# A retrieval decoder on one core: TensorE's share of the last expert sums is interleaved, and u dots are spread around the low-rank mean squares

**Profile.** How to read it: one execution, slowest core, us unless ns; L and a number is a source line. 1 busy time by engine, 2 the same in 40 slices (tenths; PEclk the granted TensorE clock), 3 DMA queues, 4 the chain that set the end, 5 groups by cost and what they waited for, 6 DMA issues and landing times.

```text
span 1978.7 us, 11143 instructions
## 1 busy us (share of the span) xinstructions
PE 984.6 (50%) x2670; PEld 483.3 (24%) x2670; DVE 1495.1 (76%) x2788; ACT 239.4 (12%) x531; POOL 974.5 (49%) x1028
## 2 busy tenths in 40 slices
PE   7598924474586067262769048374569100000650
PEld 4253512233242033131334024133234000000220
DVE  1032597998879956788879876699869989998448
ACT  1131101112020011012011001012102010000100
POOL 0000035656445635555546654465545557776664
PEclk9798967686788579585889569677779655555785
DMA  9793589999999999999999999999997889999997
GB/s 322 210 332 137 191 302 395 407 408 378 402 402 332 376 350 400 404 407 409 373 402 342 337 348 397 402 407 409 374 405 268 320 326 410 410 410 387 342 343 294
DMA packets 230607, 705.96 MB, mean 357 GB/s; under 512 B 18289, under 2 KB 38769, under 8 KB 230547
## 3 DMA queue, kind: packets, MB, share of 16 engines
q0 software_dynamic: 147456, 536.94, 70.8%
q1 hardware_dynamic: 83091, 168.35, 23.3%
HBM read 702.00 MB, written 3.21 MB: 356 GB/s over the span
## 4 chain that ended last, share of the span: by engine, by line
DVE 49%; DMA 27%; PE 15%; issue 6%; POOL 1%; ACT 1%; DVEq 1%; SPq 0%
DVE acc L660 19%; DMA rows<-peer_u,index 17%; DVE rows L650 14%; PE proj L1102 9%; DMA rows<-peer_v,index 5%; DMA weights<-w_in 4%; PE psT L1299 1%; POOL rows L444 1%; PE proj L1124 1%; PE psO L1299 1%; DVE topi L973 1%; DVE topi L966 1%; DVE gates L1019 1%; DVE gates L1017 1%; DVE gates L1020 1%
## 5 line engine op out<-in xcount | busy, mean ns | idle before, releaser
L444 POOL DMA_INDIRECT rows<-peer_u,index x512 | 481.1, 940 | 627.1 <-DVE rows L650 316.3
L650 DVE SCALAR_TENSOR_TENSOR rows<-rows,acc 128x1024 f32<-128x1024 f32 x512 | 611.4, 1217 | 94.4 <-DMA rows<-peer_u,index 87.3
L444 POOL DMA_INDIRECT rows<-peer_v,index x512 | 493.2, 963 | 359.4 <-DVE acc L660 230.7
L660 DVE SCALAR_TENSOR_TENSOR acc<-rows,coef,acc 128x1024 f32<-128x1024 f32 x376 | 484.3, 1288 | 124.7 <-DMA rows<-peer_v,index 86.5
L1102 PE MATMUL proj<-weights,hT 128*128 128x512 f32 (+2 forms) x752 | 341.9, 615 | 56.9 <-DMA weights<-w_in 47.2
L1299 PE MATMUL psT<-rows,attention 128*128 128x512 f32 x256 | 132.5, 599 | 309.2 <-DMA rows<-peer_v,index 307.4
L1102 PEld LDWEIGHTS proj<-weights,hT 128*128 128x128 f32 x752 | 154.2, 209 | 231.9 <-issue 158.7
L1299 PEld LDWEIGHTS psT<-rows,attention 128*128 128x128 f32 x256 | 48.8, 192 | 370.4 <-issue 369.6
L1124 PE MATMUL proj<-weights,hT 128*128 128x512 f32 x240 | 137.9, 727 | 0.0
L1299 PE MATMUL psO<-rows,attention 128*128 128x512 f32 x256 | 131.6, 596 | 0.0
L1094 PE MATMUL proj<-ident,hrow 128*128 128x128 f32 x64 | 14.0, 374 | 184.9 <-DVE hrow L745 164.1
(11 more groups left out here) (177 smaller groups left out, 949.7 us busy)
## 6 DMA issues: line engine op xcount, KB each, us to landing
weights<-w_in SPq DMA_DIRECT2D x33, 2048.0 KB, 18.9
weights<-w_out SPq DMA_DIRECT2D x8, 2048.0 KB, 19.1
weights<-w_pq SPq DMA_DIRECT2D x8, 2048.0 KB, 26.8
weights<-w_in SPq DMA_DIRECT2D x10, 1536.0 KB, 15.5
rows<-peer_u,index POOLq DMA_INDIRECT x512, 8.7
rows<-peer_v,index POOLq DMA_INDIRECT x512, 6.5
rows<-w_in SPq DMA_DIRECT2D x3, 2048.0 KB, 16.6
weights<-w_c SPq DMA_DIRECT2D x4, 1536.0 KB, 12.4
```

What stands on the lines that cost most here:

```text
L444: pool.indirect_dma_start(rows[:, k % RING, :], None, (peer_u, peer_v)[phase], bass.IndirectOffsetOnAxis(ap=index[:, s % 2, k:k + 1], axis ...
L650: V.scalar_tensor_tensor(out=rows[:, slot, :], in0=rows[:, slot, :], scalar=1.0, in1=acc[:, :], op0=ALU.mult, op1=ALU.mult, accum_out=acts ...
L660: V.scalar_tensor_tensor(out=after, in0=rows[:, slot, :], scalar=coef[:, bass.ds(k, 1)], in1=before, op0=ALU.mult, op1=ALU.add).then_inc(r ...
```

**Starting point.**

| what | value |
|---|---|
| median of three runs | 1980.72 us (1977.14 to 1981.19) |
| the profiled execution's own time | 1980.5 us |
| its span in the trace | 1978.7 us |
| VectorE busy | 1495.1 us (76%) |
| TensorE matmul busy | 984.6 us (50%) |
| gathers of u and v rows, transfer engines' share | 70.8% |
| other loads, transfer engines' share | 23.3% |
| chain that ended last | VectorE 49%, transfers 27%, TensorE 15% |

**Task.**

```python
def reference(...):
    for l in range(DEPTH):                                 # 2 layers
        h = rmsnorm(x, g_mix[l])
        a_qkv, b_q, b_k, b_v, c_q, c_kv, c_kr, gates = split_in_proj(h @ w_in[l])
        ...                                                # three attentions
        cq = rmsnorm(c_q, g_cq[l]) @ w_uq[l]               # the low-rank rows
        ckv = rmsnorm(c_kv, g_ckv[l]) @ w_ukv[l]
        ...
        x = x + mix @ w_out[l]
        h2 = rmsnorm(x, g_ffn[l])
        x = x + peer_ffn(h2, ...)
    return rmsnorm(x, g_final)

def peer_ffn(h, ...):                                      # idx, gate: (tokens, 8 heads x 16 picks)
    act = gelu(einsum('tkd,td->tk', u[idx], h))            # the u dots
    return einsum('tk,tkd->td', gate * act, v_e[idx])      # the v adds
```

**Modification.** In the fourth stage TensorE adds picks 1, 5, 9, ..., 125, and VectorE adds the others in an unrolled sequence. In the earlier stages TensorE keeps heads 3 and 4. Between the stages' first norm and the picks' softmax 46 dots stand as before, but 20 of them (12 before) come ahead of the mean squares of the low-rank rows, 12 (none before) between these and the wait for their root, and 14 (34 before) after the rotated key.

```diff
-FILL = (12, 34, 10, 2)
+FILL = (20, 12, 14, 10, 2)
+PE_LIST = tuple(range(PE_HEADS[0] * TOPK, PE_HEADS[0] * TOPK + PE_PICKS))
+PE_LAST = tuple(range(1, PICKS, PICKS // PE_PICKS))
...
+        def pe_picks(s):
+            return PE_LAST if s == STAGES - 1 else PE_LIST
+        def dve_before(s, k):
+            return s * (2 * PICKS - PE_PICKS) + PICKS + k - sum(1 for j in pe_picks(s) if j < k)
...
             def consumed(s, phase, k):
-                head, n = divmod(k, TOPK)
-                if phase and head in PE_HEADS:
-                    pool.wait_ge(pe_rows_used, pe_rows(s, head) + n + 1)
+                if phase and k in pe_picks(s):
+                    pool.wait_ge(pe_rows_used, s * PE_PICKS + pe_picks(s).index(k) + 1)
+                elif phase:
+                    pool.wait_ge(rows_used, dve_before(s, k) + 1)
                 else:
-                    pool.wait_ge(rows_used, dve_rows(s, phase, head) + n + 1)
+                    pool.wait_ge(rows_used, s * (2 * PICKS - PE_PICKS) + k + 1)
...
+            def last_adds():
+                s = STAGES - 1
+                for k in range(PICKS):
+                    if k not in PE_LAST:
+                        dve.wait_ge(row_in[k % RING], (row_step(s, 1, k) // RING + 1) * 16)
+                        add_step(s, k % RING, k, dve_before(s, k))
...
                 mean_square(stat[:, 1:2], crow[:, Q_RANK:Q_RANK + KV_RANK], cnorm[:, Q_RANK:], KV_RANK)\
                     .then_inc(mean_ready.sem, 1)
+                fill.part(FILL[1])
                 dve.wait_ge(root_ready.sem, root_ready.at(s, 1))
...
-                fill.part(FILL[1])
+                fill.part(FILL[2])
                 if s > 0:
                     picks_softmax(s - 1)
...
             coefficients(STAGES - 1)
-            adds = Retrieval(STAGES - 1, 1)
-            adds.part(TOPK)
-            adds.heads(PE_HEADS[0] - 1)
-            adds.over()
-            adds.heads(HEADS - 2 - PE_HEADS[-1])
-            adds.part(TOPK)
-            adds.sums()
+            last_adds()
+            Retrieval(STAGES - 1, 1).sums()
             final_norm(1)
...
             def add_rows(s):
-                for j in range(PE_PICKS):
-                    slot = j % RING
-                    pe.wait_ge(row_in[slot], (row_step(s, 1, PE_HEADS[0] * TOPK + j) // RING + 1) * 16)
+                for j, k in enumerate(pe_picks(s)):
+                    slot = k % RING
+                    pe.wait_ge(row_in[slot], (row_step(s, 1, k) // RING + 1) * 16)
                     pe.wait_ge(diag_ready, s * PE_PICKS + j + 1)
```

**Estimate beforehand.** Transfers were to bound the last adds at 1.28 us a row: 162 instead of 187 us, a gain of 25, less 5 for the ring, with 2 more from the other stages. Predicted 1959 us, range 1948 to 1969.

**After the run.** The kernel now needs 0.96% less time.

The kernel after takes 1958.4 us (median of four runs, 1956.56 to 1963.75) against 1978.93 us for the kernel before (the three runs above and one more, 1975.63 to 1981.19). The ratio is 0.9904 with a 95% interval of 0.9886 to 0.9922: about 20 us are gained, and the prediction of 1959 us holds.

The account below looks back on a forecast made before the run.

Parts of the forecast that it names:

- the idle time of VectorE would be filled: Final add stage: with every fourth row on TensorE, nothing of VectorE's 47.45 us idle time has to remain.
- The new limit: Final add stage: transfers become the limit at 1.28 us a row, as VectorE needs only 136 us.
- the ring: Final add stage: slow TensorE rows give every fourth of 8 slots back about 2 us late; 5 us taken off the gain.
- the 3.1 us that it estimated for a row: Final add stage: estimated TensorE time for one row at clock 0.5, against 1.83 us at clock 0.86.
- The sum without the ring: Final add stage: 120 x 1.28 = 154 us of gathers plus about 8 us, 162 instead of 187, a gain of 25 us.
- where 2 us were counted: Other stages: moving the dots gains 2 us in all, between 8 lost and 10 gained.
- the filled wait: Other stages: VectorE's 20.36 us root wait is filled, but most comes back as slower rows and weights, transfers being 0.99 busy.
- The normalised rows: Other stages: the normalised low-rank rows reach TensorE some 10 us later.
- The way to a slower kernel: Later normalised rows delay TensorE 10 us in each of three stages, the ring slows to 1.45 us a row: 1988 us.

**Why the prediction was right, and which of its terms missed.**

**The main cause** is that VectorE and TensorE now add at the same time in the last stretch, while the rows keep arriving. The prediction said so: the idle time of VectorE would be filled. Before, TensorE's 32 rows stood in one block, and VectorE was idle for 47.45 us; from the last coefficients to the sums it took 187.3 us. With every fourth row on TensorE it takes 166.2 us. The interleaving alone, with the dots left in their old places, gave 1957.62 us (ratio 0.9882); the same unrolled adds with the 32 rows still in one block gave 1976.28 us (0.9987) and kept an idle time of 47.22 us.

**The new limit was forecast rightly.** The prediction took the transfers, at 1.28 us a row, as what is left once the idle time is filled. After the change VectorE waits some 1.05 us ahead of most groups of three adds, four rows take 5.13 us, and the transfer engines are full at 397 GB/s. With half the bytes a row the stretch fell to 157.7 us, where the engines' share was 0.71 and GpSimd's issue of 1.25 us a gather took over. The Trainium skill (DMA: Bandwidth & Descriptors, section "Where 436 GB/s comes from") puts the ceiling of the ports at 435 GB/s and a core's share of the memory at about 358, and says that the latter binds for such transfers; this trace shows 410 GB/s over 128 us with one core at work, so here the second figure does not bind.

**One term was too large: the ring.** The prediction took 5 us off because TensorE's rows at the low clock would give their slots back late. Their slowness is real, and larger than the 3.1 us that it estimated for a row: at the low clock (granted 0.50) the two halves of a row took 2.08 and 1.91 us, at the high clock (granted 1.00) 1.13 and 1.02, and the mean granted clock of the stretch was 0.73 of full. The Trainium skill (TensorE: Matmul & The Clock Gate, section "What's actually happening") names the two levels, 1.2 and 2.4 GHz; these lengths, a factor of 1.8 to 1.9 apart, come near it. But the slowness is hidden behind the transfers: with half of TensorE's work left out the stretch took 165.0 instead of 166.3 us, the whole kernel's ratio did not move (0.9886 against 0.9882), and the gathers only took longer to land, 7.9 instead of 6.4 us.

**The sum without the ring was too short, which made up for part of this.** It took 8 rows as there at the start: 120 x 1.28 + 8 = 162 us. They had been issued, but most had not landed. The gather of the third row was issued at 1781.77 us, and VectorE waited for the row until 1790.40, 2.1 us after the coefficients. From there the other 124 rows up to its next to last add took 161.4 us (1951.79 - 1790.40), and the last two adds 2.7: together 166.2. At 1.28 us a row without any loss it would be 2.1 + 124 x 1.28 + 2.7 = 163.5 us. So late slots and pauses of the gathers together cost at most 2.7 us, where 5 were counted, and the sum before that was 1.5 us short. The stretch came out at 166.2 us against 167 in the sum partly because these two errors have opposite signs.

**The dots bring nothing, where 2 us were counted.** The prediction expected most of the filled wait to come back, because the transfer engines were already full. As far as the times show, all of it came back: the dots alone gave a ratio of 1.0 (0.9991 to 1.0009). VectorE's idle time of 20.5 and 20.4 us at the root turned into 23.1 and 20.0 us ahead of the softmax and the rotated queries, and TensorE's wait for weights rose from 47.2 to 84.1 us. In the first 40 us of the fourth stage 26 gathers instead of 13 were issued at the same 351 GB/s, and the other loads moved 2.61 instead of 5.62 MB. What the prediction did not name is what paid for this: TensorE's wait for VectorE's rotated queries fell from 62.9 to 8.4 us. This account is read from the traces; no run changed the transfers of these stages alone. Two details were off. The prediction reckons with three stages, but the wait of 20 us stood in two; in the second stage it was 0.36 us. And the normalised rows came not 10 but 16 us later: the reciprocal stands 39.1 us after the previous stage's sums before (1196.07 - 1156.98), and 54.9 after (1216.4 - 1161.48).

**The way to a slower kernel did not come.** It needed 1.45 us a row and 10 us lost in each of three stages; the rows went at 1.28 for most of the stretch, and the later normalised rows cost nothing that the run of the dots alone shows. Before, TensorE had waited 62.9 us in three stages for VectorE's rotated queries, which come later in the stage, and with the dots moved it waited 8.4: that was the slack which the delay of the rows and the 36.9 us more of waiting for weights could use up. Its figure of 1988 us does not follow from its terms either: 10 us in three stages are 30, and 1.45 us a row would still leave 187 - (120 x 1.45 + 8) = 5 us of the gain, which makes about 2006 us.

**Not foreseen** was the unrolled sequence itself: an add every 1.39 instead of 1.42 us. It is worth 2 to 3 us where VectorE sets the pace: with the 32 rows still in one block, the stretch took 183.8 instead of 187.3 us. It is no separate gain here, as the interleaved adds wait for rows.

**What to carry to other kernels.**

When two engines share a stream of rows through one ring that is filled in order, deal the rows out one by one, evenly spaced, and not in blocks. With the same work, one block of 32, four blocks of 8 and every fourth row took 183.8, 176.9 and 166.3 us with a ring of 8; other rings and other shares for TensorE were not tried. An idle gap of one engine that stands while the transfer engines are full was no reserve here: filled with work that needs more transfers, it moved to where the delayed data was awaited.

**What the runs showed that was not expected.**

TensorE's clock went up and down within the interleaved stretch, though the rows came evenly, one about every 5.12 us. In the timeline of TensorE of the kernel after:

```profile
1794.26 1.13 PE L1309 MATMUL psT<-rows,attention 128*128 128x512 f32 x2 [1.32 <-DMA rows<-peer_v,index]
1795.22 1.02 PE L1309 MATMUL psO<-rows,attention 128*128 128x512 f32 x2
...
1804.50 2.08 PE L1309 MATMUL psT<-rows,attention 128*128 128x512 f32 x2 [2.37 <-DMA rows<-peer_v,index]
1806.37 1.91 PE L1309 MATMUL psO<-rows,attention 128*128 128x512 f32 x2
```

The same 128 passes took 57.44 us in one block and 95.54 us spread out. With half of the passes the clock stayed at 0.50 throughout. At 4.0 us for a slow row it still fits into the 5.12 us between two of its rows, and halving its work saved 1.3 us of the stretch and nothing that the whole kernel's times could show.

GpSimd's issue (1.24 to 1.25 us a gather, back to back) and the transfers (1.28 us for 512 KB) lie almost on top of each other, so that halving the bytes shortened the stretch by 8.6 us and not by half. And a slot that is given back sooner does not bring its row sooner once the transfers are full: with half of TensorE's work left out the gathers took 7.9 instead of 6.4 us to land.
